# A hybrid decoder trunk on one core: the mixer phases woven, with an order of its own for each engine

## The diff under test

`ORDER` is replaced by three lists, `ORDER_P` for TensorE, `ORDER_A` for ScalarE and `ORDER_V` for VectorE, in which the steps of the mixers stand between units of the input and output projections. Steps that were one are cut into parts: the decodes (`gd`, `md`, `ld` on VectorE, `dx` as a step of TensorE), the preparation of the inverse (`invp`), head norms (`hna`, `hnb`), silu, `lsub`. The decodes have buffers of their own, and their states are loaded earlier.

The six units of the short convolution's columns are computed as positions 9 to 14 (`ZSEQ`). Its vector steps run between the rounds of the first inverse, and its result is stored to DRAM (532 KB) and loaded again before the output projection.

The output projection is split by inputs: eight units with six of the eight input tiles (`o`), woven into the GLA steps, and then GLA's two tiles (`o2`) from two weight units, each loaded with one strided DMA of 512 KB. Each of the 16 pieces is added into the residual.

The mLSTM no longer divides: the denominator's square, times the small constant, is added to the mean square in the head norm. The gate row that was made with an exponential and a reciprocal is a sigmoid on ScalarE. Table loads of ScalarE are issued by name ahead of some steps; there are 54 in the program where there were 48. Some of POOL's memsets move. The feed-forward parts keep their code.

```diff
 ZU, OU = 31, 8
+OK1, OQ = 6, 4
+OW = OU + OU // OQ
+ZSEQ = [*range(9), *range(25, 31), *range(9, 25)]
+OTILES = (2, 3, 4, 5, 0, 1, 6, 7)
...
-        ORDER = (["rnm", ("z", 0), ("z", 1), ("rows", 0), ("z", 2), ("rows", 1), ("z", 3), ("conv", 0), ("z", 4),
...
+        Z = [("z", i) for i in range(ZU)]
+        OO = [("o", i) for i in range(OU)]
+        END = [("o2", 0)] + [(s, m) for m in range(1, OU) for s in ("sq", "o2")] + [("sq", OU), "rnf"]
+
+        ORDER_P = ["rnm", *Z[0:8], "tq", Z[8], Z[9], ("l2", 0), Z[10], ("l2", 1), Z[11], "gtok", Z[12],
+                   ("glog", 0), Z[13], ("glog", 1), Z[14], ("inv", 0), ("uw", 0), Z[15], ("glog", 2), Z[16],
+                   ("glog", 3), Z[17], ("inv", 1), ("uw", 1), Z[18], "qe", "beta", Z[19], ("gst", 0), ("dx", 1),
+                   Z[20], ("gst", 1), ("dx", 2), Z[21], ("gst", 2), ("dx", 3), ("gst", 3), Z[22], "gout", Z[23],
+                   ("hn", 0), Z[24], "mbc", Z[25], ("dx", 4), Z[26], "mtok", "nq", ("dx", 5), Z[27], "mst", Z[28],
+                   "mlog", "lg", Z[29], "mout", Z[30], ("hn", 1), "ltok", "lst", OO[0], OO[1], ("dx", 6), OO[2],
+                   ("dx", 7), OO[3], "llog", OO[4], "lout", OO[5], ("hn", 2), OO[6], OO[7]] + END
+
+        ORDER_A = ["rnm", Z[0], Z[1], "rows", *Z[2:7], "rex", Z[7], "tq", "gtail", Z[8], ("silu", 0), "l2q", Z[9],
+                   ("l2", 0), Z[10], ("l2", 1), ("silu", 1), *Z[11:13], ("glog", 0), Z[13], ("glog", 1), Z[14],
+                   ("inv", 0), Z[15], ("glog", 2), Z[16], ("glog", 3), Z[17], ("inv", 1), Z[18], "qe", ("gst", 0), Z[19],
+                   Z[20], ("gst", 1), Z[21], ("gst", 2), ("gst", 3), Z[22], "gout", ("hna", 0), Z[23], ("hnb", 0),
+                   Z[24], "mbc", Z[25], ("gate", 1), Z[26], "mtok", "md", Z[27], "mst", Z[28], "mlog", "lga", Z[29], "lgb",
+                   "lk", "mout", Z[30], ("gate", 2), ("hnb", 1), "ltok", ("yhi", 0), ("yhi", 1), ("yhi", 2), "lst",
+                   "lsub", *OO[0:5], "lout", ("hna", 2), OO[5], ("hnb", 2), ("yhi", 3), OO[6], OO[7]] + END
+
+        ORDER_V = ["rnm", Z[0], Z[1], Z[2], ("rows", 0), Z[3], ("conv", 0), Z[4], ("rows", 1), Z[5], ("conv", 1), Z[6],
+                   ("conv", 2), ("rows", 2), Z[7], ("conv", 3), Z[8], ("conv", 4), Z[9], ("conv", 5), Z[10], "l2",
+                   Z[11], "gtok", Z[12], ("glog", 0), Z[13], ("glog", 1), ("invp", 0), Z[14], ("inv", 0), ("uw", 0),
+                   Z[15], ("glog", 2), Z[16], ("glog", 3), ("invp", 1), Z[17], ("inv", 1), ("uw", 1), Z[18], "qe",
+                   ("gd", 0), ("vn", 0), Z[19], ("carry", 0), ("gd", 1), Z[20], ("vn", 1), ("carry", 1), ("gd", 2), Z[21],
+                   ("vn", 2), ("carry", 2), ("vn", 3), ("carry", 3), ("gd", 3), Z[22], Z[23], ("hn", 0), Z[24], ("md", 0),
+                   Z[25], ("md", 1), Z[26], "mtok", ("md", 2), Z[27], "mst", Z[28], "mlog", "lg", Z[29], "lk", "mout", Z[30],
+                   ("hn", 1), ("ylo", 0), "lst", ("ylo", 1), ("ylo", 2), ("lsub", 0), OO[0], ("lsub", 1), ("ld", 0), OO[1],
+                   ("ld", 1), OO[2], ("ld", 2), OO[3], "llog", OO[4], OO[5], ("hn", 2), ("ylo", 3), OO[6], OO[7]] + END
...
+                for i in range(OU // OQ):
+                    u = UB[l] + ZU + OU + i
+                    sp.wait_ge(sem["w_lo"], u - RAW + 1)
+                    sp.dma_start(Wraw[:, u % RAW, 0:KT * P].rearrange("p (m n) -> p m n", m=OQ),
+                                 A["wo"][l, OQ * i:OQ * i + OQ, :, OK1 * P:KT * P].rearrange("m p n -> p m n")).then_inc(sem[f"w_raw{u % RAW}"], 16)
...
+                W(pool, "sc_v", l)
+                store(YCD[l], YC.rearrange("p j w -> p (j w)"))
...
+                pool.dma_start(YCL.rearrange("p j w -> p (j w)"), YCD[l]).then_inc(sem["state_d"], 16)
...
+            def o2(l, m):
+
+                W(pe, "wo_add", l, OU + m - 1)
+                g = UB[l] + ZU + OU + m // OQ
+                s, banks = g % SPLIT, slot(m % 2)
+                pe.wait_ge(sem["w_lo"], g + 1)
+                for i in range(KT - OK1):
+                    if m == 0:
+                        pe.wait_ge(sem["h_lo"], l * 24 + 8 + OK1 + i + 1)
+                    a = ((m % OQ) * (KT - OK1) + i) * P
+                    for h in range(2):
+                        out, t = banks[:, h, :], slice(h * HALF, (h + 1) * HALF)
+                        mm(out, Whi[:, s, a:a + P], Hhi[:, OK1 + i, t], i == 0, False)
+                        mm(out, Whi[:, s, a:a + P], Hlo[:, OK1 + i, t], False, False)
+                        last = mm(out, Wlo[:, s, a:a + P], Hhi[:, OK1 + i, t], False, i == KT - OK1 - 1)
+                inc(last, "unit_done" if m % OQ == OQ - 1 else "od_p")
...
-                    act.activation(halves(rb), ps[96:100], ACT.Copy)
+                    act.activation(halves(rb), ps[96:100], ACT.Sigmoid)
...
             def mout(l):
-                W(dve, "da_a", l)
+                W(dve, "da_a", l, 1)
+                own(dve, "dec_v")
                 tt(DA[:, :, 0:T], DA[:, :, 0:T], EMN[:, :, 0:T], ALU.max)
                 done()
-                inc(dve.reciprocal(DA[:, :, 0:T], DA[:, :, 0:T]), "v_ord")
+                stt(DA, DA, EPS, DA, ALU.mult, ALU.mult)
+                W(dve, "hsq_a", l, 2)
                 done()
-                tt(OM[:, :, 0:T], PS[:, 4:6, :], DA[:, :, 0:T], ALU.mult, "mo_v")
-
-            def md(l):
+                tt(SQM, SQM, DA, ALU.add, "mo_v")
+
...
+            def ld(l, part):
                 q, k, v = (LA[:, 2 * i:2 * i + 2, T:TOK] for i in range(3))
+                if part == 0:
+                    dve.wait_ge(sem["state_d"], l * 80 + 80)
+                    tt(SDG, SDG, wide(GG[:, :, T:TOK]), ALU.mult)
+                    tt(DXG, wide(v), irep4, ALU.mult, "dx_v")
+                elif part == 1:
+                    W(dve, "dx_p", l, 6)
+                    done()
+                    tt(DXG, sums, wide(k), ALU.mult)
+                    done()
+                    tt(SDG, SDG, DXG, ALU.add)
+                    done()
+                    tt(DXG, SDG, wide(q), ALU.mult, "dx_v")
+                else:
+                    W(dve, "dx_p", l, 7)
+                    tt(DXG, sums, irep4, ALU.mult)
+                    done()
+                    inc(dve.tensor_reduce(sm(6), DXG, AX.X, ALU.add), "dec_v")
...
+            def inv(l, hp):
                 for v in range(1, 7):
+                    if hp == 0 and v < 6:
+                        taps(l, v)
```

581 lines of the change are left out of this document (300 added, 281 removed), and 6 rows, old and new, of the table ORDER.

## The program it belongs to

```python
z = jnp.einsum('bld,de->ble', h, w_in).astype(f32)
hm, C1, n1, m1 = _mlstm(heads(mq), heads(mk), heads(mv), ...)
y_a = jax.nn.sigmoid(mo) * _headnorm(hm, mlstm_norm)
ho, Sg1 = _gated_delta(_l2norm(heads(cq)), _l2norm(heads(ck)), heads(cv), per_head(decay), ...)
y_b = _headnorm(ho, gdn_norm) * jax.nn.silu(gz)
cu, sbuf1 = _causal_conv(sc * sh, sbuf0, sc_conv_w)
y_c = sb * cu
hl, Sl1 = _gla(heads(lq), heads(lk), heads(lv), heads(gate_log), Sl0)
y_d = _headnorm(hl, gla_norm) * jax.nn.silu(lr)
y = jnp.einsum('ble,ed->bld', jnp.concatenate([y_a, y_b, y_c, y_d], axis=-1), w_out)
```

## Baseline

| | us |
|---|---|
| median of 3 runs | 2292.27 (2291.63 to 2294.8) |
| the profiled execution | 2298.78 |
| its span, first to last instruction | 2297.1 |
| mixer part of layer 0, first unit to the end of the output projection | 29 to 602 |
| mixer part of layer 1 | 1012 to 1592 |

### Profiler output for the unedited kernel

One profiled execution on the slowest core, in us unless ns is written; L12 is line 12 of the kernel. 1 busy time (PEld: TensorE's weight loads), 2 busy tenths in 40 slices (PEclk: granted clock), 3 DMA queues, 4 the chain that ended last, 5 costly groups with the idle time before them and its releaser, 6 DMA issues.

```text
span 2297.1 us, 35255 instructions
## 1 busy us (share of the span) xinstructions
PE 1956.7 (85%) x14245; PEld 1844.6 (80%) x14245; DVE 1188.7 (52%) x1775; ACT 865.1 (38%) x1289; POOL 173.2 (8%) x220
## 2 busy tenths in 40 slices
PE   4888769786899999968798598868799999999993
PEld 4878658685799999968687487856799999999982
DVE  4643423445433233347334334454678887887773
ACT  5422123332422122144311132423455655565552
POOL 2011100010100000010012000100000000000011
PEclk9988868878899999989888778979799999999995
DMA  4200001111663233222100001113577877787773
GB/s 135 85 28 19 10 20 44 51 48 55 255 268 110 75 93 99 95 51 70 43 10 19 20 28 58 56 47 105 157 242 259 268 215 245 253 269 220 244 230 86
DMA packets 72305, 269.07 MB, mean 117 GB/s; under 512 B 13600, under 2 KB 14000, under 8 KB 70144
## 3 DMA queue, kind: packets, MB, share of 16 engines
q1 hardware_dynamic: 61216, 219.77, 30.3%
q0 software_dynamic: 10976, 47.68, 6.3%
HBM read 233.16 MB, written 34.25 MB: 116 GB/s over the span
## 4 chain that ended last, share of the span: by engine, by line
PE 71%; DVE 16%; ACT 7%; issue 4%; DMA 2%; POOL 0%; DVEq 0%; POOLq 0%; SPq 0%; ACTq 0%
PE ps L604 69%; DVE sb_w_lo L2198 3%; DVE sb_s L1571 3%; ACT sb_s L1114 2%; DVE sb_s L1579 2%; DVE sb_afg L2234 1%; ACT L1114 1%; DVE sb_y L1571 1%; ACT sb_w_hi L1106 1%; DVE sb_w_lo L1562 1%; PE ps L704 1%; DVE sb_h_lo L1571 1%; DMA sb_w_raw<-in_wd 1%; PE ps L1046 1%; ACT sb_y L1114 0%
## 5 line engine op out<-in xcount | busy, mean ns | idle before, releaser
L604 PE MATMUL ps<-sb_h_hi,sb_w_hi 128*128 128x260 f32 x1952 | 579.5, 297 | 46.2 <-DVE sb_h_lo L1571 29.3
L604 PE MATMUL ps<-sb_h_hi,sb_w_lo 128*128 128x260 f32 x1952 | 566.9, 290 | 0.0
L604 PE MATMUL ps<-sb_h_lo,sb_w_hi 128*128 128x260 f32 x1952 | 566.7, 290 | 0.0
L604 PEld LDWEIGHTS ps<-sb_h_hi,sb_w_hi 128*128 128x128 f32 x1952 | 385.6, 198 | 59.6 <-issue 43.5
L604 PE MATMUL ps<-sb_hg,sb_w_hi 128*128 128x320 f32 x1408 | 379.1, 354 | 15.2 <-DVE sb_w_lo L2198 8.3
L604 PEld LDWEIGHTS ps<-sb_h_lo,sb_w_hi 128*128 128x128 f32 x1952 | 385.1, 197 | 2.1 <-issue 1.8
L604 PEld LDWEIGHTS ps<-sb_h_hi,sb_w_lo 128*128 128x128 f32 x1952 | 384.1, 197 | 0.0
L1106 ACT ACTIVATE sb_w_hi<-sb_w_raw 128x1024 fp32r<-128x1024 f32 (+1 forms) x140 | 153.1, 1094 | 598.3 <-PE ps L604 598.3
L1562 DVE TENSOR_TENSOR sb_w_lo<-sb_w_raw,sb_w_hi 128x1024 fp32r<-128x1024 f32 (+1 forms) x140 | 177.6, 1270 | 385.4 <-ACT sb_w_hi L1106 385.3
L1501 ACT ACTIVATE sb_w_hi<-sb_w_raw 128x1024 fp32r<-128x1024 f32 (+1 forms) x241 | 276.1, 1146 | 253.1 <-PE ps L604 238.1
L604 PE MATMUL ps<-sb_hg,sb_w_lo 128*128 128x160 f32 x1408 | 332.7, 236 | 0.0
(11 more groups left out here) (260 smaller groups left out, 2466.3 us busy)
## 6 DMA issues: line engine op xcount, KB each, us to landing
sb_w_raw<-in_wgu SPq DMA_DIRECT2D x223, 512.0 KB, 4.0
sb_w_raw<-in_wd SPq DMA_DIRECT2D x80, 704.0 KB, 7.0
sb_w_raw<-in_wz SPq DMA_DIRECT2D x62, 512.0 KB, 3.5
rows_y<-sb_s POOLq DMA_DIRECT2D x16, 1280.0 KB, 28.5
sb_w_raw<-in_wo SPq DMA_DIRECT2D x16, 512.0 KB, 3.6
rows_y<-sb_x POOLq DMA_DIRECT2D x16, 320.0 KB, 5.4
sb_x<-in_xT SPq DMA_DIRECT2D x8, 260.0 KB, 5.6
rows_h<-sb_rows POOLq DMA_DIRECT2D x5, 416.0 KB, 5.1
```

The lines of the kernel that those rows point to most:

```text
L604: return pe.matmul(out, lhsT, rhs, start=start, stop=stop, skip_group_check=True)
```

## Forecast, written ahead of the run

TensorE's waits and half clock bound the kernel. Per layer 45.4 us less idle and 13 less clock loss make 58.4; 117 for two, 6 more in layer 1, 123: 2176 profiled, 2169 median, range 2110 to 2232.

## Timing with the edit

Run time went down by 7.9%.

| | before | after |
|---|---|---|
| median, us | 2293.5 (4 runs) | 2113.8 (4 runs) |
| ratio | | 0.921 (95% interval 0.920 to 0.923) |
| profiled execution, us | 2298.8 | 2111.8 |
| mixer part of layer 0, TensorE idle, us | 107.5 | 51.3 |
| the same, TensorE busy, us | 465.5 | 430.7 |

The forecast was 2169 with a range of 2110 to 2232. The kernel became 180 us faster where 124 were forecast.

What follows compares the result with a forecast made beforehand.

Steps and rivals of the forecast that it cites:

- the pot: Mixer part: TensorE's waiting (107.5 us) and half-clock loss (51 us), 158 us a layer, all the change can draw from.
- Idle time by stage: Mixer part of a layer: TensorE's idle time, summed over the stages, falls from 107.5 to 62 us.
- The wait of 7.0 us at the gate rows: TensorE's wait for a weight split at 63.6: goes to about 0.7 us with splits ahead and the reciprocal gone.
- the decode stage of before: DeltaNet decode: four products one behind another with nothing on TensorE beside them; 31.3 us idle goes to 8.5.
- The last stage: GLA phase with output projection: 26.2 us idle instead of 24.9, some 10 of it before the sixth decode product.
- the last loop: End of the output projection: VectorE's 2.1 us per piece against 1.46 of matmuls, 5 us over eight pieces, 3.6 at first two.
- The clock: Half-clock loss in a layer: 51 us falls to 38, 13 less; 29 if it follows idle time, 51 if not.
- the stretch from 484 to 505: GLA chunk: TensorE busy 18.8 of 21 us at clock 0.51, read as small products, not idle time, which the change keeps.
- The waits did not come back: Rival: waits return behind splits, 15 us a layer, and the clock stays low, 13 more; 2226 us, chance 0.20.
- Better than counted: Rival: idle time falls to 40 and clock loss to 20, a layer gains 98.5; 2089 us, chance 0.12.
- the slower case: Rival: every unit waits 2.3 us for its split, 180 us against 123; 2349 us, chance 0.05.
- The table loads: ScalarE: 1.28 us each, six more make 8 us; the skill's drain of about 1.38 us per switch left out.

Runs made afterwards that it cites:

- e7_before_fill2: The kernel before with 110 extra unread TensorE products a layer, aimed at eleven long waits, no wait moved: 2264.2 us.
- e1: The changed kernel with the eight output projection units behind all GLA steps again instead of between them: 2165.3 us.
- e2: The changed kernel with the units at positions 19 to 21 in one piece ahead of the DeltaNet decode and chunk states: 2138.1 us.
- e5: The changed kernel with VectorE's order undone at two places: a split behind the gate rows, each inverse's preparation behind the next unit's split: 2141.9 us.
- e3: The changed kernel with the cost of both divisions put back as reciprocals into buffers nobody reads: 2132.3 us.
- f3: The changed kernel with the edits of f1 and f2, plus VectorE's step for two DeltaNet chunk states ahead of the next unit's split: 2088.9 us.
- f1: The changed kernel with ScalarE's second gate behind the third output unit and the logarithm's table load ahead of the wait for the norm's products: 2106.3 us.
- f2: The changed kernel with the first part of the GLA decode ahead of the second part of the subtractions on VectorE: 2108.0 us.
- g2: The changed kernel with six TensorE pauses of some 2.2 us a layer between units of the input projection: 2151.3 us.

## Afterwards

### Why the prediction was right, and where it was short

**What bounds it.** That TensorE's waits and its clock are the pot held: 158 us a layer were put in it, and the change took 91 (56 + 35) in layer 0 and 93 in layer 1.

**Idle time by stage.** Forecast and measured: 8.0 and 6.5; 5.4 and 6.0; 8.5 and 8.7; 1 + 13 and 12.4; 26.2 and 17.9. Four stages are within 2 us, also their single waits: 2.1 ahead of `tq` (2.0), 5.2 in the chunk states (5.1), 6.9 ahead of `ltok` (6.6). The wait of 7.0 us at the gate rows is gone; it stood ahead of the fifth unit, not the sixth as I wrote. In the decode stage of before three decode products follow one another, not four, and one unit lies among them. The last stage was put too high: 8.2 instead of some 10 ahead of the sixth decode product, and 3.0 us in all in the last loop, where 5 and 3.6 were counted; 12 matmuls with their start take about 1.7 us there, not 1.46. The terms written down for this stage also add up to 25.2, not 26.2. Layer 1 was to lose 6 us more of idle time than layer 0; it lost 2.3 us more.

**The clock, the step that was mis-sized.** I took 51 us of clock loss down to 38 and so counted 13 a layer; it fell by 34.8, to some 16, outside the 29 to 51 that I had allowed. The ground for staying high was the stretch from 484 to 505, which I read as small products that hold the clock down by themselves. That reading was wrong: the same products take half the time in e7_before_fill2, in the order of before, with idle time ahead of them filled, and in after, where the stretch from 455 to 475 above runs at 1.00. The reading would have fitted the mLSTM states, which keep their half clock in all three kernels. With the fall in proportion to the idle time, which I had worked out and not taken, 51 × 51.3 / 107.5 = 24 would have stood there; measured was even less.

There is no fixed price of idle time. From before to after 0.63 us of busy time went with each us of idle time (35.2 / 55.9); against after it is 0.45 in e1, 0.61 in e2, 0.98 in e5, 1.3 in e3, 0.57 in f3, and nothing in f1 and f2.

In the profiled executions the gain was 187 us where 123 were counted. The 64 us between them are the clock (21.8 and 21.7 us more than counted in the two layers), idle time (10.8 us more in layer 0, 8.3 of them in its last stage, and 7.1 in layer 1) and some 3 us outside the mixer parts. The median lies only 55 us below the forecast, mostly because before's profiled execution was 5 us above its median and after's 2 us below. That the time still lies in the stated range is owed to the margin below 2128 that was left for a part of the better case, not to the sum.

**The rivals.** The waits did not come back: splits ahead of the mixer steps are a gain (e5). The rule of the Trainium skill that I set beside that rival ("TensorE: Matmul & The Clock Gate", section "A second HAM failure mode: psum-queue depth-cycling") is borne out by g2: short pauses do bring the clock down. What did not follow is the rival's time, since the idle time of the layer was halved. "Better than counted", at 0.12, came nearest in time (2089) and in the clock: its 40 us of idle and 20 of clock loss against 51 and 16. The point of decision of the slower case, 1.5 us in every slot, was never near: waits on a split make 0.4 us in the layer.

**The table loads.** They cost their 1.28 us and no more: in the rows of ScalarE above each activation starts within 0.02 us of the end of its load, and each load within 0.02 us of the end of what stands ahead of it, and f1 took away one load with its silu and hid another for 3.33 us. The drain that the Trainium skill adds ("ScalarE: Activation LUTs", section "What ACT_TABLE_LOAD costs") would have made it 2 × 1.38 us more. Here the measurement decides against it.

**What stays open.** The five parts that were undone one at a time are worth 51, 24, 19, 28 and 32 us, 155 of the 180. They need not add up, and the cutting of the decodes into parts, their own buffers, the split of the output projection by inputs and POOL's moves were not undone. Why the last mLSTM states run at half clock while TensorE is busy was not tested. The way of the short convolution's result through DRAM was not tried alone; no wait of TensorE in the rows of after ends on it.

### What to carry to other kernels

Where one engine is fed by chains of small steps on others, count its idle time stage by stage, and add to it the clock that goes with it: in most of these runs one us of waiting came with about half to one us more of busy time, in two with none. An order of its own for each engine lets the long work lie between the steps of a chain, and the preparation of the next long piece ahead of the chain instead of behind it; each of these places is worth a test of its own, since the same instructions in another order made 24 to 51 us. What is left after a weave is read the same way: three waits named by the trace, four moved list entries and one table load put earlier gave another 25 us.

### What the runs showed of the hardware that was not expected

- Products that nobody reads, put into TensorE's waits, made the kernel before faster: 2264 instead of 2294 us, at a clock of 0.92 instead of 0.85 in layer 0. With fewer of them (four waits of 2.7 to 3.3 us left) it was 2290, no gain.
- Six pauses of 2.3 us between dense units cost as much as two of 6.9: 2151 and 2145 us, against 2114 without them; the clock over the stretch is 0.92 and 0.87, where it is 1.00 without them.
- The same 64 small products of the GLA chunk take 422 ns each in before and 276 in the filled kernel, in the same order and with the same wait of 2.2 us just ahead of them.
- The last chunks of the mLSTM states run at 0.50 in before, in the filled kernel and in after, with TensorE busy for 8.1 of some 8.2 us.
